# Hybrid decoder layer: the first input in two blocks instead of four, and four more warm-up matmuls

## What was changed

The head comes in two blocks of four slices each. A block has rows of 6160 bytes: four slices of x and their four weight tiles of K. Everything that waits for a block now waits for one of two. The order of the instructions on every engine stays the same, and four more matmuls of ones stand ahead of the K tile.

```diff
-PAIRS = KT // 2
-HEAD_X = 2 * KW
-HEAD = HEAD_X + 2 * P
+PARTS = 2
+PER = KT // PARTS
+HEAD_X = PER * KW
+HEAD = HEAD_X + PER * P
...
         def x_slice(k):
-            return x_pair(k // 2)[:, k % 2, :]
+            return x_part(k // PER)[:, k % PER, :]
...
-            for i in range(1, PAIRS):
+            for i in range(1, PARTS):
                 sp.dma_start(head[:, KT + i * HEAD:KT + (i + 1) * HEAD], head_d[i - 1]).then_inc(head_in[i], 16)
...
             for i in range(KT // 2):
-                act.wait_ge(head_in[i], 16)
-                act.activation(xsq[:, 2 * i:2 * i + 2, :], x_pair(i), ACT.Square).then_inc(x_squared, 1)
+                act.wait_ge(head_in[2 * i // PER], 16)
+                first = 2 * i % PER
+                act.activation(xsq[:, 2 * i:2 * i + 2, :], x_part(2 * i // PER)[:, first:first + 2, :], ACT.Square).then_inc(x_squared, 1)
...
-                    if in_head and k % 2 == 0:
-                        pe.wait_ge(head_in[k // 2], 16)
+                    if in_head and k % PER == 0:
+                        pe.wait_ge(head_in[k // PER], 16)
...
             pe.wait_ge(ones_set, 1)
-            for _ in range(10):
+            for _ in range(14):
                 pe.matmul(PROJ[2][:, 0:P], ones[:, :], ones[:, :], start=True, stop=True)
...
             for i in range(KT // 2):
-                dve.wait_ge(head_in[i], 16)
+                dve.wait_ge(head_in[2 * i // PER], 16)
```

More of the change, by code:

```diff
@@ L87, in build @@
     first_d = nc.dram_tensor("x_and_k_first", (P, KT + HEAD), F32, kind="ExternalInput").ap()
-    head_d = nc.dram_tensor("x_and_k", (PAIRS - 1, P, HEAD), F32, kind="ExternalInput").ap()
+    head_d = nc.dram_tensor("x_and_k", (PARTS - 1, P, HEAD), F32, kind="ExternalInput").ap()
     v_tile_d = nc.dram_tensor("v_tile", (P, KT * P), F32, kind="ExternalInput").ap()
@@ L109, in build @@
         q_gain = sbuf("q_gain", [P, 1])
-        head = sbuf("head", [P, KT + PAIRS * HEAD])
+        head = sbuf("head", [P, KT + PARTS * HEAD])
         xg = sbuf("xg", [P, KT, KW])
@@ L179, in build, with x_part @@
         wd_lo = sbuf("wd_lo", [P, RING, D], F32R)
-        def x_pair(i):
+        def x_part(i):
             return head[:, KT + i * HEAD:KT + i * HEAD + HEAD_X].rearrange("p (k t) -> p k t", t=KW)
         def x_slice(k):
-            return x_pair(k // 2)[:, k % 2, :]
+            return x_part(k // PER)[:, k % PER, :]
         def k_weights(k):
-            first = KT + k // 2 * HEAD + HEAD_X + k % 2 * P
+            first = KT + k // PER * HEAD + HEAD_X + k % PER * P
             return head[:, first:first + P]
@@ L211, in build @@
         slot_in = [sem(f"slot_in{i}") for i in range(SLOTS)]
-        head_in = [sem(f"head_in{i}") for i in range(PAIRS)]
+        head_in = [sem(f"head_in{i}") for i in range(PARTS)]
         coef_in = sem("coef_in")
@@ L982 @@
         cols = rows.T.reshape(KT, P, KW)
-        pairs = [np.concatenate([cols[2 * i], cols[2 * i + 1], k_tile[:, 2 * i * P:(2 * i + 2) * P]], axis=1)
-                 for i in range(PAIRS)]
-        in_maps.append({"x_and_k_first": np.concatenate([gain, pairs[0]], axis=1), "x_and_k": np.stack(pairs[1:]),
+        parts = [np.concatenate([*cols[PER * i:PER * (i + 1)], k_tile[:, PER * i * P:PER * (i + 1) * P]], axis=1)
+                 for i in range(PARTS)]
+        in_maps.append({"x_and_k_first": np.concatenate([gain, parts[0]], axis=1), "x_and_k": np.stack(parts[1:]),
                         "v_tile": v_tile, "coef": coef, "const": constants(core), "weights": chunks[1:]})
```

## The computation

```python
h = rms_norm(x, attn_norm_w)
q, k, v, bg, cg, u = split(h @ w_in)          # 512, 128, 128, 512, 512, 512 columns
q, k = rms_norm(q per head), rms_norm(k per head)
attn = sliding_window_attention(q, k, v, sinks)   # window 128, 8 query heads, 2 K/V heads
conv = bg * causal_dwconv3(cg * u)
x = x + concat(rms_norm(attn), rms_norm(conv)) @ w_out
g, uu = split(causal_dwconv3(rms_norm(x) @ w_up))  # 2816 each
x = x + (silu(g) * uu) @ w_down               # all float32, x is 1024 x 1024
```

## The kernel as it stood

| what | before |
|---|---|
| time, median of 3 runs | 186.34 us (186.15 to 186.44) |
| profiled execution: its time, its span | 186.01 us, 184.2 us |
| busy PE, DVE, ACT | 177.2, 122.0, 61.6 us |
| TensorE clock granted, slowest core | 0.999 |
| head blocks, KB each and median us from issue to landing | first 389.0 KB, 4.7; the other three 385.0 KB, 8.1 |

### Profiler output for the unedited kernel

One profiled execution on the slowest core, in us unless ns is written; L12 is line 12 of the kernel. 1 busy time (PEld: TensorE's weight loads), 2 busy tenths in 40 slices (PEclk: granted clock), 3 DMA queues, 4 the chain that ended last, 5 costly groups with the idle time before them and its releaser, 6 DMA issues.

```text
span 184.2 us, 3528 instructions; the slowest of 8 cores (183.0 to 184.2 us)
## 1 busy us (share of the span) xinstructions
PE 177.2 (96%) x1367; PEld 165.7 (90%) x1367; DVE 122.0 (66%) x358; ACT 61.6 (33%) x140; POOL 9.0 (5%) x28
## 2 busy tenths in 40 slices
PE   7769999999999999999999999999999999999993
PEld 7539999799799999999999999999999999999981
DVE  0272114898142320799999999888888888898853
ACT  2222224285322133633444433332223333323130
POOL 1000000000010273000000000000000000000000
PEclk9999999999999999999999999999999999999999
DMA  4999999999999289999999999998989999400003
GB/s 121 264 319 323 343 331 342 359 327 354 338 324 327 123 294 313 310 345 320 329 350 347 329 349 345 315 338 299 333 326 285 302 295 338 167 0 0 4 0 114
DMA packets 7935, 50.38 MB, mean 274 GB/s; under 512 B 880, under 2 KB 1264, under 8 KB 2160
## 3 DMA queue, kind: packets, MB, share of 16 engines
q1 hardware_dynamic: 7632, 49.82, 81.0%
q10 hardware_dynamic: 288, 0.35, 0.5%
HBM read 49.64 MB, written 0.52 MB: 272 GB/s over the span
## 4 chain that ended last, share of the span: by engine, by line
PE 91%; DMA 5%; DVE 1%; SPq 1%; issue 0%; DVEq 0%
PE bank L498 68%; PE bank L676 17%; DMA head<-x_and_k 5%; PE bank L534 1%; PE bank L580 1%; PE bank L523 1%; DVE xsq L714 1%; PE bank L569 0%; PE bank L689 0%; SPq L298 0%; PE bank L547 0%; PE bank L587 0%; PE bank L625 0%; DVE x_sum L724 0%; PE bank L564 0%
## 5 line engine op out<-in xcount | busy, mean ns | idle before, releaser
L498 PEld LDWEIGHTS bank<-x1g,ring 128*128 128x128 f32 x704 | 81.9, 190 | 1.7
L498 PE MATMUL bank<-x1g,ring 128*128 128x130 f32 x704 | 82.2, 274 | 0.0
L498 PE MATMUL bank<-xg,ring 128*128 128x132 f32 (+2 forms) x272 | 34.3, 283 | 0.0
L498 PEld LDWEIGHTS bank<-xg,ring 128*128 128x128 f32 x272 | 32.4, 190 | 1.6 <-issue 0.8
L881 DVE TENSOR_TENSOR wd_lo<-ring,wd_hi 128x1024 fp32r<-128x1024 f32 x22 | 26.8, 1219 | 3.5 <-ACT wd_hi L464 3.5
L464 ACT ACTIVATE wd_hi<-ring 128x1024 fp32r<-128x1024 f32 x22 | 22.9, 1046 | 0.0
L477 ACT ACTIVATE act_hi<-gated 128x128 fp32r<-128x128 f32 x22 | 6.9, 312 | 36.8 <-DVE gated L890 36.8
L676 PE MATMUL bank<-wd_hi,act_hi 128*128 128x512 f32 x44 | 19.1, 434 | 0.0
L475 ACT ACTIVATE silu_g<-acc_g 128x128 f32<-128x128 f32 x22 | 6.9, 312 | 32.1 <-DVE acc_g L874 32.1
L676 PE MATMUL bank<-wd_lo,act_hi 128*128 128x512 f32 x44 | 17.4, 395 | 0.0
L676 PE MATMUL bank<-wd_hi,act_lo 128*128 128x512 f32 x44 | 17.3, 393 | 0.0
(11 more groups left out here) (118 smaller groups left out, 125.5 us busy)
## 6 DMA issues: line engine op xcount, KB each, us to landing
ring<-weights SPq DMA_DIRECT2D x45, 1024.0 KB, 10.0
head<-x_and_k SPq DMA_DIRECT2D x3, 385.0 KB, 8.1
ring<-v_tile SPq DMA_DIRECT2D x1, 512.0 KB, 10.1
head<-x_and_k_first SPq DMA_DIRECT2D x1, 389.0 KB, 4.7
const_sb<-const SPq DMA_DIRECT2D x1, 256.5 KB, 12.7
out_rows<-prob ACTq DMA_DIRECT2D x1, 256.0 KB, 2.1
out_rows<-prob SPq DMA_DIRECT2D x2, 128.0 KB, 1.8
coef_sb<-coef ACTq DMA_DIRECT2D x1, 86.0 KB, 4.9
```

Source lines behind the costliest of these rows:

```text
L498: mm = pe.matmul(out, k_weights(k) if in_head else w[:, (t * KT + k) * P:(t * KT + k + 1) * P], rhs(k), start=k == 0, stop=k == KT - 1)
```

## On the chip

Run time stayed within half a per cent, up by 0.35%.

The changed kernel takes 187.0 us, the kernel before 186.37 us beside it (medians of 17 runs each). The ratio is 1.0035, with a 95% interval of 1.0019 to 1.0051: slower by 0.35%, or 0.65 us.

A forecast was written before the change was run, and what follows sets the result against it. The prediction took the arrival of the head to bound the kernel. A cost of 1.4 us behind the last landing, less 1.0 us from a faster head, gave a loss of 0.4 us: 186.7 us, range 185.6 to 187.7.

The forecast's parts named there:

- A shift of the head goes to the end unchanged: After the sum of squares: TensorE, busy 177.2 of 184.2 us, runs nearly without a gap, so a shift reaches the end unchanged.
- Behind the last landing the change costs 1.4 us: VectorE's work from last landing to the sum's matmul: 3.9 us with two blocks against 2.5 before, 1.4 us more.
- The head lands 1.0 us earlier: Early transfers: fewer issues and longer rows fill part of the gaps, bringing the last landing from 11.26 to near 10.25 us.
- So a loss of 0.4 us in all: Whole kernel: 1.4 us more behind the last landing, 1.0 us gained from the transfers; slower had a chance of 0.50.
- The first block near 7.5 us, the ones near 7.6: Start of the head: first block lands near 7.5 us; fourteen matmuls of ones end near 7.6 and delay it little.
- The other side, a last block near 9.2 us: Head transfers: if short rows and transfer count caused most of the slow start, 185.7 us; chance of faster 0.32.

## Review

### Why the prediction was right

The main cause of the slowdown is the work that waits for the last landing: with four slices in the last block instead of two, the matmul of the sum of squares starts 3.66 us after that landing instead of 2.54. With the four old transfers untouched, and only the waits taken two blocks at a time (and fourteen ones), the kernel took 187.63 us beside 186.37, a ratio of 1.006: the wait alone makes it slower, and the two larger transfers give part of it back, since the changed kernel measured 186.96 us in the same comparison.

- *A shift of the head goes to the end unchanged.* Right. From the matmul of the sum to the end of the span core 7 takes 170.4 us before and 170.5 us after.
- *Behind the last landing the change costs 1.4 us.* Right in its mechanism, too large by 0.3 us: it is 3.66 - 2.54 = 1.12 us. I put two more slices to scale (0.62 us) and an older add (0.75 us) into VectorE's chain, as durations, but VectorE starts an operation before the one ahead of it has ended. The older add takes 0.69 us, and the next scaling starts 0.61 us after it (11.17 to 11.78 us on core 7); the two scalings behind it have the next add 0.52 us after their start (11.78 to 12.30). That VectorE sets this and that the older add is part of it was shown by doing that add ahead of the wait: the sum then followed at 3.06 us, and the mean span fell from 0.76 to 0.17 us above the kernel before. So about half of the 1.12 us is the adds' order, and the other half, 3.06 - 2.54 = 0.52 us, is two slices more to scale on VectorE, for whose sum TensorE still waited.
- *The head lands 1.0 us earlier.* About twice what it was. The landing moved from 10.40 to 9.94 us in the mean of eight cores, and from the four old transfers with waits for two at a time to the changed kernel, which differ in the transfers alone, the mean span moved by 0.47 us. I took the low rates early on for gaps that fewer issues and longer rows would fill; but what was moved from 2 to 7 us rose only from 1,090 to 1,134 KB on core 7, and from 1,182 to 1,239 KB in the mean of eight cores, where four profiles with the same two transfers range from 1,144 to 1,239. So the gaps of the slow start stayed, and what brought the half microsecond is not shown.
- *So a loss of 0.4 us in all.* The loss is 1.12 - 0.47 = 0.65 us, near what was measured (187.0 - 186.37 = 0.63 us; the mean span grew by 0.76 us when the kernel was measured again). The forecast lies within 0.3 us of it partly by luck, since of its two errors one is a cost too large by 0.3 us and the other a gain too large by 0.5.
- *The first block near 7.5 us, the ones near 7.6.* Core 7 has 7.39 and 7.40. The fourteen ones are no cost: with ten of them and the two larger transfers the ratio stayed at 1.0036.
- *The other side, a last block near 9.2 us.* One core of eight reached 9.21 us after the change; the mean did not come near.

Why the landing is late at all is seen only in part. By 10.64 us core 7 had moved about 2,230 KB (its windows added up), while the head and the coefficients together are 774 + 770 + 86 = 1,630 KB: some 600 KB of later transfers had come ahead of the last rows of the head. The Trainium skill, "DMA: Bandwidth & Descriptors", section "Why a DMA increments its semaphore by 16 and not by 1", says that the engines of one transfer finish independently and the semaphore counts them all; these 600 KB agree with it, though the profile's rows do not name the engine that moved them. In the mean of eight cores it was 605 KB before the change, 490 and 579 KB in the two profiles of the changed kernel, and 717 KB with three transfers (four, two and two slices), although those three were issued ahead of all the weights as well. Open is why more comes ahead with three, so that they landed last, at 11.01 us, after both two (10.19) and four with batched waits (10.63). Two transfers with every row in two pieces landed at 10.76 us and moved fewer bytes early (1,042 KB from 2 to 7 us, mean of eight cores), but their issue was longer as well (0.64 us instead of 0.38), so the length of the rows was not tried by itself.

### What to carry to other kernels

A larger block saves transfers but makes all its work wait for its last byte: price the chain behind the last landing, on the engine that releases the next one, before counting what the transfer gains. When transfers are merged, look at the order on the engine behind them as well; here one add whose data had long come stood behind the new wait, and moving it gave back about 0.6 us of span. And price a chain by the distances between starts in the timeline, not by sums of durations: here 1.12 us against 1.4.

### What the runs showed of the hardware

- TensorE's granted clock falls to half inside the head, on some cores and in some runs, and can cost next to nothing there. With the older add done ahead of the wait core 7 ran its ones until 6.7 us, paused 2.18 us, went on at 8.88, and at about 9.2 us the clock fell to 0.50, that is 1.2 GHz; eight K slices took 5.40 us, and the sum came 3.88 us after the landing instead of 3.06. Core 0 paused 2.18 us in the same run and kept its clock, so a pause is not enough to tell. In the kernel before core 4 was at 0.50 from 9 to 12 us, and its sum still followed the landing by 2.59 us, since VectorE ended last there (the weight load waited 0.19 us for its sum). The Trainium skill, "TensorE: Matmul & The Clock Gate", section "Part 1: The HAM clock gate (the "warmup" mystery)", calls the slow clock the default that activity lifts; that the fall on core 7 came after a pause agrees with it.
- The record of that clock is not complete. With ten ones, core 2 shows 1.00 throughout the head, while its sixteen K matmuls took 6.39 us back to back; without a fall eight of them take 1.98 us.
- The number of transfers does not order the landings: two, three and four transfers of the same bytes had their last block used at 10.19, 11.01 and 10.63 us (means of eight cores of one profile each; two transfers gave 9.94 to 10.43 us in four profiles).
- VectorE's operations overlap a little: a 0.69 us add of the changed kernel is followed by the next operation 0.61 us after its start.
